# Two-layer transformer trunk with a mixture of experts: a weight ring of ten slots instead of nine, middle expert groups written out, another order around the last group

**Trace summary.** One profiled execution on the slowest core, in us unless ns is written; L12 is line 12 of the kernel. 1 busy time (PEld: TensorE's weight loads), 2 busy tenths in 40 slices (PEclk: granted clock), 3 DMA queues, 4 the chain that ended last, 5 costly groups with the idle time before them and its releaser, 6 DMA issues.

```text
span 1183.8 us, 12151 instructions
## 1 busy us (share of the span) xinstructions
PE 924.7 (78%) x5054; PEld 405.3 (34%) x5054; DVE 269.4 (23%) x700; ACT 181.1 (15%) x417; POOL 23.0 (2%) x34
## 2 busy tenths in 40 slices
PE   8999976767676766787999997767676667677876
PEld 7865321212121212132488552212122222222332
DVE  4645310101010101011644361010101010101055
ACT  2233210101010101010324240101010101010121
POOL 1000100000000000000110000000000000000000
PEclk9999987979797989799999999888788878888998
DMA  9954899999999999999973189999999999999950
GB/s 353 405 205 177 349 429 427 429 426 430 426 428 429 427 429 429 428 424 401 388 292 124 57 318 430 427 429 427 429 428 426 430 428 428 429 427 430 413 195 35
DMA packets 52065, 439.14 MB, mean 371 GB/s; under 512 B 3890, under 2 KB 5554, under 8 KB 29490
## 3 DMA queue, kind: packets, MB, share of 16 engines
q1 hardware_dynamic: 51058, 437.38, 89.2%
q10 hardware_dynamic: 576, 1.05, 0.2%
q0 software_dynamic: 384, 0.05, 0.0%
HBM read 437.42 MB, written 1.05 MB: 370 GB/s over the span
## 4 chain that ended last, share of the span: by engine, by line
DMA 53%; PE 43%; DVE 2%; SPq 1%; issue 1%; ACT 0%; DVEq 0%
DMA ring<-in_w_gate 19%; DMA ring<-in_w_down 18%; DMA ring<-in_w_up 15%; PE bank L1253 13%; PE bank L1022 7%; PE bank L1030 6%; PE bank L1289 5%; PE bank L1148 5%; PE bank L1239 3%; SPq L362 1%; PE bank L1122 1%; PE bank L1139 1%; PE bank L990 1%; DMA ring<-in_w_in_a 1%; PE bank L1187 1%
## 5 line engine op out<-in xcount | busy, mean ns | idle before, releaser
L1253 PE MATMUL bank<-ring,scratch 128*32 128x512 f32 x2048 | 312.4, 669 | 115.0 <-DMA ring<-in_w_up 69.8
L1289 PE MATMUL bank<-ring,scratch 128*32 128x512 f32 x1024 | 175.7, 723 | 87.3 <-DMA ring<-in_w_down 76.5
L1253 PEld LDWEIGHTS bank<-ring,scratch 128*32 128x32 f32 x2048 | 72.5, 119 | 312.1 <-issue 160.7
L1289 PEld LDWEIGHTS bank<-ring,scratch 128*32 128x32 f32 x1024 | 38.6, 129 | 212.4 <-DMA ring<-in_w_down 109.4
L916 DVE TENSOR_TENSOR acc<-acc,bank 128x512 f32<-128x512 f32 x64 | 42.0, 677 | 292.6 <-PE bank L1321 292.6
L1239 PE MATMUL bank<-scratch,h 128*128 128x128 f32 x512 | 72.9, 293 | 20.4 <-DVE acc L916 20.4
L1022 PE MATMUL bank<-hT,ring 128*128 128x256 f32 (+2 forms) x464 | 83.2, 336 | 0.4 <-DMA ring<-in_w_in_a 0.4
L1239 PEld LDWEIGHTS bank<-scratch,h 128*128 128x128 f32 x512 | 64.0, 200 | 55.5 <-DVE acc L916 27.3
L548 ACT ACTIVATE scratch<-bank,cols_ln 128x128 f32<-128x128 f32 x128 | 51.7, 454 | 204.0 <-PE bank L1239 202.8
L1022 PEld LDWEIGHTS bank<-hT,ring 128*128 128x128 f32 (+1 forms) x464 | 72.5, 189 | 9.1 <-ACT hT L458 1.1
L1030 PE MATMUL bank<-ring,hT 128*128 128x512 f32 (+1 forms) x192 | 70.5, 522 | 0.2 <-ACT hT L467 0.2
(11 more groups left out here) (150 smaller groups left out, 532.5 us busy)
## 6 DMA issues: line engine op xcount, KB each, us to landing
ring<-in_w_gate SPq DMA_DIRECT2D x64, 2048.0 KB, 25.2
ring<-in_w_up SPq DMA_DIRECT2D x64, 2048.0 KB, 26.0
ring<-in_w_down SPq DMA_DIRECT2D x64, 2048.0 KB, 23.4
ring<-in_w_ple_gate SPq DMA_DIRECT2D x4, 2048.0 KB, 25.0
ring<-in_w_in_a SPq DMA_DIRECT2D x3, 2048.0 KB, 14.6
ring<-in_w_o_a SPq DMA_DIRECT2D x2, 2048.0 KB, 20.9
ring<-in_w_q_b SPq DMA_DIRECT2D x2, 2048.0 KB, 21.4
ring<-in_w_o_b SPq DMA_DIRECT2D x2, 2048.0 KB, 19.7
```

What stands on the lines that cost most here:

```text
L1253: ins = mm(o[lane, :], xgT[:, k, lane], expert_row(S, first_slot, kind, quarters, e, k), start=(k == 0), stop=(k == GATE_ROWS - 1))
L1289: return mm(bank[4 + half_][lane, :], midT[:, k, lane], expert_row(S, c, DOWN, in_quarters(DOWN, place), e, k)[:, half_ * 512:(half_ + 1) ...
```

**Old kernel.**

- time, median of three runs: 1186.33 us
- the profiled execution, its time: 1185.61 us
- its span: 1183.8 us
- PE busy: 924.7 us (78%)
- PEld busy: 405.3 us (34%)
- DVE busy: 269.4 us (23%)
- ACT busy: 181.1 us (15%)
- DMA moved: 439.14 MB, mean 371 GB/s
- chain that ended last: DMA 53%, PE 43%, DVE 2%

**Reference program.**

```python
for i in range(DEPTH):
    mix = dsa_attention(...) if i == 0 else moba_attention(...)
    h = layer_norm(ALPHA * h + mix, ln_g[i, 0], ln_b[i, 0])
    ffn = hier_moe(h, ...)            # routes 256 tokens x 2 experts, 32 experts
    h = layer_norm(ALPHA * h + ffn, ln_g[i, 1], ln_b[i, 1])
    ple = (p[i] @ w_ple[i]) * jax.nn.sigmoid(h @ w_ple_gate[i])
    h = layer_norm(ALPHA * h + ple, ln_g[i, 2], ln_b[i, 2])

def expert_block(args):               # in hier_moe, for every expert e
    xb, e = args
    return (jax.nn.silu(xb @ w_gate[e]) * (xb @ w_up[e])) @ w_down[e]
```

**Patch.**

- The ring has ten slots. [...]
- The loads of a slot signal one semaphore for the whole program, with a wait on 16 x (uses of the slot so far), instead of one per slot, layer and kind.
- Groups 1 to 6 are written out in each layer; the hardware loop is gone from the main path.
- The question on more than 32 tokens, and the general path behind it, stand ahead of group 7 instead of behind it, on SyncE too.
- In group 7 VectorE adds only block 0's two results; then it does block 0's LayerNorm, then block 1's two additions and statistics, then block 1's LayerNorm. TensorE waits for block 0's first addition ahead of its three filler products and the transposes, and block 0's and block 1's results and the gate products change PSUM banks (0/1/2/3 shift among 2 to 5).
- In the last layer the last gate product (block 1, second half) is computed as two quarters of 256 columns in two banks, and its sigmoid, product, sum and statistics on ACT and DVE go by quarters.

```diff
-SLOTS = 9
+SLOTS = 10
-LOOPED = 3
+        landed = [sem(f"landed{i}") for i in range(SLOTS)]
...
+        def landed_here(eng, position):
+            eng.wait_ge(landed[position % SLOTS], 16 * (position // SLOTS + 1))
...
         def comb_bank(place, k):
-            return k + 2 if place is LAST else k
+            return (4, 5, 2, 3)[k] if place is LAST else k
...
         def passes(eng, layer, group, new_round=None, restore=None):
             top = eng.value_load(most[0:1, 0:1], min_val=0, max_val=T)
-            with eng.Fori(0, (NGRP - 2) // LOOPED) as i:
-                for q in range(1, LOOPED + 1):
-                    group(S, i * LOOPED + q, i * LOOPED + q, i, q, 0, MIDDLE)
-            group(S, NGRP - 1, NGRP - 1, 0, NGRP - 1, 0, LAST)
+            for q in range(1, NGRP - 1):
+                group(S, q, q, 0, q, 0, MIDDLE)
             if new_round:
-                eng.wait_ge(S.added, TB + ADDS * NGRP)
+                eng.wait_ge(S.added, TB + ADDS * (NGRP - 1))
             with eng.If(top > CAP):
...
+                if restore:
+                    restore(M)
+            group(S, NGRP - 1, NGRP - 1, 0, NGRP - 1, 0, LAST)
...
 # SyncE, in the loop over the 96 chunks
+                    if c == (NGRP - 1) * GCH:
+                        sp.wait_ge(max_ready, layer + 1)
+                        top = sp.value_load(most[0:1, 0:1], min_val=0, max_val=T)
+                        with sp.If(top > CAP):
...
 # ScalarE, embedding
+                    elif m == 3 and layer + 1 == DEPTH:
+                        act.wait_ge(gate_dot, 2 * DEPTH + 1)
+                        nc.scalar.activation(gate[:, m, 0:256], bank[3][:, 0:256], ACT.Sigmoid).then_inc(gate_sig, 1)
+                        act.wait_ge(dense_used, W_PG[layer] + 2)
+                        nc.scalar.activation(gate[:, m, 256:512], bank[4][:, 0:256], ACT.Sigmoid).then_inc(gate_sig, 1)
+                        continue
...
 # VectorE
-                for k in range(4):
+                for k in range(2 if place is LAST else 4):
...
+            def last_additions(S):
+                for k in range(2, 4):
+                    dve.wait_ge(S.comb, (NGRP - 1) * 4 + (k + 1))
+                    a = acc[:, 1, (k - 2) * 512:(k - 1) * 512]
+                    V.tensor_tensor(a, a, bank[comb_bank(LAST, k)][:, :], ALU.add).then_inc(S.added, 1)
+                for k in range(2, 4):
+                    dve.wait_ge(S.added, TB + ADDS * NGRP + (k - 3))
+                    stats_of(1, k - 2)
...
-                for b in range(TB):
-                    if b:
-                        for j in range(2):
-                            stats_of(b, j)
-                    normalize(3 * layer + 1, b)
+                dve.wait_ge(main[layer].added, TB + ADDS * NGRP - 2)
+                normalize(3 * layer + 1, 0)
+                last_additions(main[layer])
+                normalize(3 * layer + 1, 1)
...
 # TensorE
-                pe.wait_ge(main[layer].added, TB + ADDS * NGRP)
+                pe.wait_ge(main[layer].added, TB + ADDS * (NGRP - 1) + 1)
                 stay_warm(3, bank[4])
-                turn(event + 2, 2, 0)
+                turn(event + 2, 4, 0)
...
+                        if b and j and layer + 1 == DEPTH:
+                            rows(bank[3][:, 0:256], w, b, 0, 256, event + 2).then_inc(gate_dot, 1)
+                            rows(bank[4][:, 0:256], w, b, 256, 256, event + 2).then_inc(dense_used, 1)
...
-    nc = bacc.Bacc("TRN2", target_bir_lowering=False, num_devices=1)
+    nc = bacc.Bacc("TRN2", target_bir_lowering=False, num_devices=1, dynamic_dma_scratch_size=1024)
```

More of the change, by code:

```diff
@@ L54 @@
 SCRATCH = 3840
-SLOTS = 9
+SLOTS = 10
 SLOT = 4096
-LOOPED = 3
 MORE_SLOTS = 8
 PAIR = 2 * GCH
-assert LOOPED * GCH % SLOTS == 0 and (NGRP - 2) % LOOPED == 0
 assert PAIR % MORE_SLOTS == 0 and NGRP % 2 == 0
@@ L102, in trunk @@
         stats = sb("stats", [P, TB, 2, 6])
+        stats4 = sb("stats4", [P, 4, 6])
         mv = sb("mv", [P, TB, 6])
@@ L163, in trunk @@
         consts_ready = sem("consts_ready")
-        dense_landed = [sem(f"dense_landed{i}") for i in range(SLOTS)]
+        landed = [sem(f"landed{i}") for i in range(SLOTS)]
         dense_used = sem("dense_used")
@@ L200, in __init__ @@
                 self.slots, self.looped, self.credit = slots, looped, credit
-                self.landed = [sem(f"landed{i}_{name}") for i in range(slots)]
+                self.landed = [sem(f"landed{i}_{name}") for i in range(slots)] if looped else landed
                 self.used = sem(f"used_{name}")
@@ L217, in trunk @@
         attn = [Attention(layer) for layer in range(DEPTH)]
-        main = [Pass(f"main{layer}", SLOTS, LOOPED * GCH, 0) for layer in range(DEPTH)]
+        main = [Pass(f"main{layer}", SLOTS, 0, 0) for layer in range(DEPTH)]
         more = [Pass(f"more{layer}", MORE_SLOTS, PAIR, MORE_SLOTS) for layer in range(DEPTH)]
@@ L239, in trunk @@
         for layer in range(DEPTH):
-            main[layer].turn, more[layer].turn = len(STREAM) % SLOTS, 0
+            main[layer].turn, more[layer].turn = len(STREAM), 0
             STREAM += [(layer, c) for c in range(NGRP * GCH)] + [("dense", j) for j in range(BEFORE[layer], BEFORE[layer + 1])]
@@ L249, in dense_here @@
         def dense_here(eng, j):
-            slot = DENSE_AT[j] % SLOTS
-            eng.wait_ge(dense_landed[slot], 16 * sum(at_ % SLOTS == slot for at_ in DENSE_AT[:j + 1]))
+            landed_here(eng, DENSE_AT[j])
+        def landed_here(eng, position):
+            eng.wait_ge(landed[position % SLOTS], 16 * (position // SLOTS + 1))
         def ln_col(n, k, c):
@@ L285, in expert_here @@
         def expert_here(eng, S, turn, c):
+            if not S.looped:
+                landed_here(eng, S.turn + c)
+                return
             eng.wait_ge(S.landed[(S.turn + c) % S.slots], turn * (16 * (S.looped // S.slots)) + 16 * (c // S.slots + 1))
         def comb_bank(place, k):
-            return k + 2 if place is LAST else k
+            return (4, 5, 2, 3)[k] if place is LAST else k
         def wturn_bank(place):
@@ L312, in down_done, with passes @@
             eng.wait_ge(S.used, n * GCH + S.credit + GCH)
-        def passes(eng, layer, group, new_round=None, again=None):
+        def passes(eng, layer, group, new_round=None, restore=None):
             S, M = main[layer], more[layer]
@@ L338, in passes @@
                 eng.wait_ge(M.added, TB + ADDS * NGRP * (ROUNDS - 1))
-                if again:
-                    again(M)
+                if restore:
+                    restore(M)
+            group(S, NGRP - 1, NGRP - 1, 0, NGRP - 1, 0, LAST)
         block = ctx.enter_context(nc.Block())
@@ L347, in load_dense @@
             def load_dense(j):
-                sp.dma_start(dense_slot(j), dense[j][0]).then_inc(dense_landed[DENSE_AT[j] % SLOTS], 16)
+                sp.dma_start(dense_slot(j), dense[j][0]).then_inc(landed[DENSE_AT[j] % SLOTS], 16)
             def load_expert(S, layer, first_group, c, place=MIDDLE):
@@ L391, in _ @@
                         sp.dma_start(ple_w, w_ple[layer].rearrange("(k p) n -> p k n", p=P)).then_inc(small_in, 16)
+                    if c == (NGRP - 1) * GCH:
+                        sp.wait_ge(max_ready, layer + 1)
+                        top = sp.value_load(most[0:1, 0:1], min_val=0, max_val=T)
+                        with sp.If(top > CAP):
+                            sp.wait_ge(S.used, c)
+                            sp.sem_inc(M.used, MORE_SLOTS)
+                            with sp.Fori(0, ROUNDS - 1) as r:
+                                with sp.Fori(0, NGRP // 2) as i:
+                                    for m in range(PAIR):
+                                        sp.wait_ge(M.used, r * (NGRP * GCH) + i * PAIR + (m + 1))
+                                        load_expert(M, layer, i * 2, m)
+                            sp.wait_ge(M.used, MORE_SLOTS + (ROUNDS - 1) * NGRP * GCH)
                     slot_free(start + c)
                     load_expert(S, layer, 0, c, FIRST if c < GCH else LAST if c >= (NGRP - 1) * GCH else MIDDLE)
[L395 to L405, removed]
                 for j in range(BEFORE[layer], BEFORE[layer + 1]):
@@ L564, in embedding @@
                     normalize_high(1 + 3 * layer, b)
-                    scale_hT(2 + 3 * layer, 2 - 2 * b, b)
+                    scale_hT(2 + 3 * layer, 4 - 2 * b, b)
                 for m in range(4):
@@ L568, in embedding @@
                         act.wait_ge(gate_dot, 2 * layer + m + 1)
+                    elif m == 3 and layer + 1 == DEPTH:
[4 more added lines that the diff above has]
+                        continue
                     else:
                         act.wait_ge(dense_used, W_PG[layer] + m - 1)
-                    nc.scalar.activation(gate[:, m, :], bank[4 + m % 2][:, :], ACT.Sigmoid).then_inc(gate_sig, 1)
```

(63 more changed lines are left out.)

**Forecast.** The ring's loads at 428 GB/s bound the expert stages, TensorE attention and the gate. Gains of 9.8 + 6.6 + 1.0 + 1.2 = 18.6 us gave about 1167.7 us, between 1162 and 1175, with 0.94 for faster.

**Outcome.** The edit saved 1.5% of the run time.

The changed kernel takes 1168.49 us, the median of four runs (1168.15 to 1169.47), against 1186.13 us (1185.09 to 1189.67) for the kernel before on the same chip. The ratio is 0.9849 with a 95% interval of [0.9831, 0.9868]: 17.6 us faster by the medians, 15.7 to 20.0 by the interval, where 18.6 were forecast (1167.7 us from the first median of 1186.33). The profiled execution took 1168.70 us, its span is 1166.5 us.

The account below looks back on a forecast made before the run.

Parts of the forecast that it names:

- One more block in each full-ring stall: Two stalls before the saturated stage: a tenth slot lands one more 2.097 MB block in each, 4.9 us each, 9.8 in all.
- The order between the last group and the gate: Between group 7 and the gate: additions moved back and branch gone start the transposes 3.3 us earlier per layer, 6.6 us.
- The quarters of the last gate product: At the last gate: quarters overlap half of the sigmoid, product, sum and statistics with TensorE, 1.0 us after overheads.
- The dip at the last down blocks: Last down chunks waiting for slots: the dip to 410 GB/s shrinks with a tenth slot, 0.6 us a layer, 1.2 in all.
- Written-out groups: Expert groups: more code to fetch, but TensorE has over 25% slack there, so nothing was booked.
- way to the other side: Twelve written-out groups: code fetches stop an engine 2 us or more each, ring drains, some 24 us back, 1192 us; slower 0.03.

**Why the prediction was right, and where two of its terms were not.**

**The main cause.** The 17.6 us come from two things of about the same size. One more slot of the ring gives 9.9 us: the changed kernel with nine slots took 1178.42 us and with eight 1188.37 us, against 1168.49 with ten (9.6 us by the ratios, each to the kernel before as it ran beside that kernel). The other order around the last group, with the quarters at the end, gives 8.6 us: alone, on nine slots and with the hardware loop, it took 1178.39 us beside 1186.99 us for the kernel before. The sum of the two single effects is 18.5 us, the change as a whole brought 17.6; the 0.9 us between them lie inside the intervals (7.7 to 11.5 us for the order alone, 15.7 to 20.0 for the whole). That the total came within 1 us of the forecast is in part luck: one term too large and one too small cancelled, as the paragraphs below show.

**One more block in each full-ring stall, forecast 9.8 us: right.** The forecast took 2.097 MB / 428 GB/s = 4.9 us for each of the two stalls. The three ring sizes lie on a line with 9.9 us a slot, and by the traces the tenth slot takes 4.3 us from the part up to the last down products of layer 0 and 5.2 us from the same part of layer 1. The reason holds as well: the middle groups run at 428 GB/s with eight, nine and ten slots, while from 60 to 80 us, in the attention of layer 0, the DMA engines move 393 GB/s with ten slots and 285 with nine, which is one block more. What a slot buys is a block loaded in advance while TensorE holds the ring.

**The order between the last group and the gate, forecast 6.6 us: right in kind, small in size.** It measured 7.9 us in the traces (22.00 to 17.81 us in layer 0, 21.58 to 17.87 in layer 1). The forecast read layer 1 of the old trace: block 0's LayerNorm stood behind block 1's additions and a branch, and six filler products, started behind both, held the transposes 1.6 us past the normalized rows. From there it put the transposes 3.3 us earlier, and layer 1 shows just that: they start 8.60 us behind the last down products instead of 11.90. Two things were left out. Layer 0 was priced by layer 1's rows, though its fillers took 3.79 us and not 3.08, at a granted clock of 0.57; there the transposes moved by 4.1 us (8.54 instead of 12.63). And the granted clock behind the gap was taken as given. These are, from the kernel before, layer 0's fillers and the last additions of layer 1, and then windows of the kernel before and of the changed kernel at the transposes of layer 1 (the number after POOL's is the granted clock):

```profile
564.35 3.79 PE L990 MATMUL bank<-causal,ident 128*128 128x384 f32 x6 [3.50 <-issue]
...
1137.21 1.27 DVE L916 TENSOR_TENSOR acc<-acc,bank 128x512 f32<-128x512 f32 x2
```

```profile
1135.00:1140.40 5.40, 2.03 (x5) 0.57 (x3) 4.53 (x13) 0.00 (x0) 0.00 (x0) 1.00 0.79 290
1140.40:1143.40 3.00, 2.91 (x7) 1.50 (x8) 2.76 (x9) 0.81 (x1) 0.00 (x0) 0.71 0.09 31
1143.40:1146.00 2.60, 2.60 (x11) 1.97 (x10) 2.32 (x12) 1.53 (x5) 0.00 (x0) 0.68 0.00 0
```

```profile
1124.00:1127.40 3.40, 2.35 (x7) 0.96 (x6) 3.05 (x14) 0.42 (x1) 0.00 (x0) 1.00 0.58 223
```

Before, TensorE stood idle for 3.46 us there and was then granted 0.71 and 0.68 of its full clock on average; now it idles for 1.1 us and keeps 1.00, up to 1136 us. From the first transpose to the first gate product it takes 1.30 us instead of 1.70, the 0.4 us that layer 1 gained beyond its 3.3. The clock records of the eight traces hold 1.00 and 0.50 and nothing between: in the kernel before it was 0.50 from 1141.67 to 1145.08 us and 1.00 on both sides, and the means of 0.71 and 0.68 are windows split between the two.

Both halves of the order count. With block 1's additions put back in front of the LayerNorm and the fillers left early, the kernel took 1171.94 us, 3.5 us more, and the transposes of layer 1 started 9.79 us behind the last down products. So of the 3.3 us, 2.1 (11.90 to 9.79) came with the early fillers and the question moved away, and 1.2 (9.79 to 8.60) with the LayerNorm ahead of the additions; the later start also cost 1.4 us in each layer in block 0's gate products, at a granted clock that fell to 0.56. The start of the fillers was the tighter limit, as the forecast had it, and the LayerNorm comes right behind it. With the fillers put back behind all four additions and the new order on VectorE kept, the kernel took 1180.65 us, 12.2 us more. That is more than the whole order brings and is not its price: the fourth addition now stands behind the LayerNorm and ends 9.7 us behind the last down products, where it ended at 7.0 in the kernel before. So the late additions without the early fillers are slower than the old order (22.38 and 22.75 us from the last down products to the gate of block 1, against 22.00 and 21.58), while the early fillers without the late additions still gain (20.45 and 20.51 us).

The traces show one thing more in the old order. The last addition ended at 1138.48 us, but the fillers started only at 1140.49, 2.0 us later, with the question on more than 32 tokens between them and a fetch of a 16 KB piece of code from 1137.82 to 1139.01. Layer 0 shows the same 2 us. With the question ahead of group 7 and the same wait on four additions they started 0.05 us behind the last one. Moving the question away from TensorE is thus a part of the gain; no run moved it alone, and how much of the 2 us was the fetch is open.

**The quarters of the last gate product, forecast 1.0 us: right.** From the gate of block 1 to the end the traces take 30.75 us before and 29.77 after. A step behind the last product takes 0.42 us on 256 columns, where it took 0.69 on 512.

**The dip at the last down blocks, forecast 1.2 us: this step failed.** The forecast read 410 GB/s in the last group as blocks that waited for slots, and expected a tenth slot to fill it. The same 20 us of the last group in the changed kernel, which is 12.6 us ahead by then (the last two numbers are the share of busy DMA time and GB/s; before they were 1.01 and 410):

```profile
1087.40:1107.40 20.00, 18.79 (x122) 8.15 (x111) 2.14 (x4) 0.92 (x2) 0.00 (x0) 1.00 1.01 411
```

The tenth slot changed nothing there: 411 GB/s instead of 410, and the share of busy DMA time is 1.01 with nine and with ten slots, so the engines were not short of work. The blocks themselves are slower. A down block of the last group, which is loaded in quarters with 4 KB runs, lands 5.1 to 5.3 us behind the one before it (mean over its 16 signals), and a dense block with 2 KB runs 5.4 to 5.6, against 4.9 for the whole experts with 16 KB runs, and this with eight, nine and ten slots alike. A packet of 16,384 bytes took 615 ns in the trace of the kernel before, one of 4,096 bytes 164 ns and one of 2,048 bytes 89 ns, which for the same 16,384 bytes are 656 and 712 ns. That the shorter runs are the reason is read from this order; no run changed them alone. The 9.5 us that the tenth slot gives in the traces leave no room for a further 1.2 beside the 9.8 of the two stalls. The share stands in the next to last column of the row that the forecast used, and it did not use it.

**Written-out groups, forecast 0: right for the time.** Writing them out alone changed the ratio to 1.0008 [0.9995, 1.0022], and on top of the new order, together with the landing semaphores, the medians are the same (1178.42 and 1178.39 us). The forecast's way to the other side, that the fetches of more code drain the ring and give some 24 us back, did not come; its 2 us or more in each of twelve groups were the author's estimate. Eleven more 16 KB pieces of code are fetched (44 instead of 33). In the trace of the changed kernel each has 16,384 bytes and took 0.9 to 1.1 us, and the middle groups stay at 428 GB/s; the late signal described at the end is the part of their cost that may be seen.

**The sum.** The term that failed (1.2 us too much) and the one that was too small (1.3 us too little in the traces) nearly cancel. The rest of the miss lies in layer 0's expert stage, which gave 3.6 us where the slot alone promised 4.9. Its last block landed 4.2 us earlier (551.05 instead of 555.25 us); 0.6 us were lost behind that landing, since TensorE took that block up at once in the kernel before, but in the changed kernel it was still in filler products, as a piece of the changed kernel's chain of waits and the window ahead of it show:

```profile
549.13 2.56 PE bank L1018 x6
```

```profile
545.90:549.00 3.10, 3.02 (x16) 0.50 (x16) 0.00 (x0) 0.00 (x0) 0.00 (x0) 0.60 1.04 397
```

The granted clock was 0.60 in this window, so the down products ahead of the fillers took 3.15 us, where they took 1.92 at 1.00 in the kernel before. The first expert group also started 0.6 us later (117.68 against 117.04 us). How much of that reaches the end is open: in the kernel with the late fillers, which has ten slots too, the group started 0.7 us earlier than in the changed one and its last block landed only 0.2 us earlier.

**What to carry to other kernels.**

A slot more in a ring that feeds a saturated stage was worth one block's transfer time here for each stall in which the ring was full (4.9 us, 9.9 measured for two), and nothing inside the stage (428 GB/s with eight, nine and ten slots); it could be priced from the block's size and the rate of the full queue, and from eight to ten slots the time moved linearly. Before a dip in GB/s is put down to waiting, read the share of busy DMA time beside it: at 1.01 here the dip was not a lack of loads, and a slot did not fill it. Where one engine hands over to TensorE, move what the handover doesn't need behind it, and start fillers early enough to end before it; the first without the second was slower here than neither. Count the clock too: here the gate products behind a gap of 1.11 us took 7.11 us, and 8.54 us behind one of 2.31. A block that has landed is not yet taken up (0.6 us passed in layer 0 of the changed kernel); look at what TensorE does at that moment, fillers too.

**What the runs showed of the hardware that was not expected.**

A wait of 1.11 us on TensorE ahead of the transposes left the granted clock at 1.00, one of 2.31 us at the same place was followed by 0.76 and then 0.56, and block 0's gate products took 8.54 us instead of 7.11. Layer 0 of the same two traces shows the same pair (1.11 and 2.31 us; 0.74 and then 0.57 behind the longer one; 7.11 and 8.49 us). All four had 2.1 us of fillers in front.

A block is taken up when the last of its 16 signals is there (555.25 us for the last expert block of layer 0 in the old kernel, whose products start at 555.30), and these drift apart while the queue is full: by 3.6 us in the middle of the old kernel's experts and 4.7 us at that last block, by 5.6 us in the experts of layer 0 in the changed one. In the middle groups of the changed kernel the drift grew in single steps of about 1.5 us, two in each layer, each 2.6 to 3.2 us behind the start of a 16 KB code fetch; in the old kernel there were smaller steps too, of 0.5 to 0.8 us. It went back to about 1 us where the ring stalled (0.76 us at block 115 of the changed kernel). The traces do not show which DMA engine gives which of the 16 signals, nor which one fetches the code, and no run took a fetch away.
